# Attention on one core: the scaling of the probabilities in one GpSimd instruction for two heads, with part of it on the scalar engine

**Profile.** How to read it: one execution, slowest core, us unless ns; L and a number is a source line. 1 busy time by engine, 2 the same in 40 slices (tenths; PEclk the granted TensorE clock), 3 DMA queues, 4 the chain that set the end, 5 groups by cost and what they waited for, 6 DMA issues and landing times.

```text
span 1618.2 us, 32501 instructions
## 1 busy us (share of the span) xinstructions
PE 1511.9 (93%) x12225; PEld 1368.6 (85%) x12225; DVE 789.6 (49%) x1459; ACT 609.6 (38%) x1067; POOL 330.3 (20%) x336
## 2 busy tenths in 40 slices
PE   4899998899999999999988999997989999999996
PEld 3799996799999999889757755565949999999995
DVE  2534435666515664362132277656275663266634
ACT  3423333533323333252242266643353342233422
POOL 0011122011101112300003389951211110011120
PEclk9899999899999999999998899999989999999998
DMA  8523337333332333623963214643562333233321
GB/s 291 175 79 91 91 117 263 115 91 91 104 91 79 91 96 108 227 74 102 225 188 66 93 28 131 194 120 89 183 233 78 88 101 92 83 91 90 110 72 59
DMA packets 270472, 193.81 MB, mean 120 GB/s; under 512 B 32771, under 2 KB 236851, under 8 KB 270245
## 3 DMA queue, kind: packets, MB, share of 16 engines
q1 hardware_dynamic: 267761, 184.38, 38.1%
q10 hardware_dynamic: 2628, 8.33, 1.5%
HBM read 186.80 MB, written 10.45 MB: 122 GB/s over the span
## 4 chain that ended last, share of the span: by engine, by line
PE 77%; POOL 8%; DVE 8%; ACT 3%; SPq 2%; issue 1%; DMA 1%; DVEq 0%; ACTq 0%
PE pu L783 67%; POOL Pb L2120 8%; PE pu L719 2%; DVE x L1678 1%; PE pn L703 1%; PE pu L731 1%; PE pn L901 1%; DVE nt L1677 1%; PE pm L719 1%; DVE rstd L1645 1%; DVE nt L1658 1%; DMA xs<-in_x_prompt 1%; DVE Ss L1868 0%; DVE h_lo L1668 0%; PE pn L950 0%
## 5 line engine op out<-in xcount | busy, mean ns | idle before, releaser
L783 PE MATMUL pu<-h_hi,w_hi 128*128 128x260 f32 x2240 | 457.9, 286 | 21.0 <-DVE h_lo L1668 17.1
L783 PE MATMUL pu<-h_hi,w_lo 128*128 128x260 f32 x2240 | 454.5, 285 | 0.0
L783 PE MATMUL pu<-h_lo,w_hi 128*128 128x260 f32 x2240 | 454.4, 285 | 0.0
L783 PEld LDWEIGHTS pu<-h_hi,w_hi 128*128 128x128 f32 x2240 | 349.2, 191 | 28.1 <-issue 19.7
L783 PEld LDWEIGHTS pu<-h_hi,w_lo 128*128 128x128 f32 x2240 | 348.9, 190 | 0.0
L783 PEld LDWEIGHTS pu<-h_lo,w_hi 128*128 128x128 f32 x2240 | 348.6, 190 | 0.0
L1694 DVE TENSOR_TENSOR w_lo<-w_raw,w_hi 128x1024 fp32r<-128x1024 f32 (+1 forms) x164 | 215.7, 1316 | 245.3 <-ACT w_hi L1144 210.4
L1144 ACT ACTIVATE w_hi<-w_raw 128x1024 fp32r<-128x1024 f32 (+1 forms) x158 | 175.9, 1117 | 62.2 <-PE pu L783 62.2
L783 PE MATMUL pu<-act_hi,w_hi 128*128 128x260 f32 x832 | 167.8, 283 | 0.1
L783 PE MATMUL pu<-act_hi,w_lo 128*128 128x260 f32 x832 | 167.5, 283 | 0.0
L783 PE MATMUL pu<-act_lo,w_hi 128*128 128x260 f32 x832 | 167.3, 282 | 0.0
(11 more groups left out here) (313 smaller groups left out, 1634.4 us busy)
## 6 DMA issues: line engine op xcount, KB each, us to landing
w_raw<-in_ffn_w_up SPq DMA_DIRECT2D x88, 512.0 KB, 3.8
mw_z<-in_mod_w SPq DMA_DIRECT2D x14, 2048.0 KB, 13.0
w_raw<-in_ffn_w_down SPq DMA_DIRECT2D x32, 704.0 KB, 4.4
w_raw<-in_a_w_in SPq DMA_DIRECT2D x24, 512.0 KB, 3.7
mw_w<-in_mod_w SPq DMA_DIRECT2D x6, 2048.0 KB, 12.5
mw_h<-in_mod_w SPq DMA_DIRECT2D x4, 2048.0 KB, 11.0
w_raw<-in_w_kv SPq DMA_DIRECT2D x12, 512.0 KB, 3.6
w_raw<-in_a_w_out SPq DMA_DIRECT2D x8, 512.0 KB, 3.5
```

The lines of the kernel that those rows point to most:

```text
L783: last = mm(pu[slot][:, PSO + HALF * c:PSO + HALF * (c + 1)], w[:, k, :], h[:, k, HALF * c:HALF * (c + 1)], start=(k == 0 and w is w_hi[s] ...
```

**Starting point.**

| what | us |
|---|---|
| median of three runs | 1619.73 |
| span of the profiled execution | 1618.2 |
| first and last start of a GpSimd scaling | 922.1 and 1073.1 |
| stretch of four steps from 970.58 to 980.03 | 9.45 |
| ... TensorE busy in it | 8.82 |
| ... GpSimd busy in it | 8.50 |
| ... VectorE busy in it | 6.77 |
| ... scalar engine busy in it | 6.18 |
| GpSimd's first two scalings, as they stand on the chain that ended last | 3.12 |

**Reference program.**

```python
def masked_softmax(s, mask):
    s = jnp.where(mask, s, -jnp.inf)
    m = jnp.max(s, axis=-1, keepdims=True)
    p = jnp.exp(s - m)
    d = jnp.sum(p, axis=-1, keepdims=True)
    return p / jnp.where(d > 0, d, 1.0)
...
    o_s = ...   # selected keys:  softmax(q k_sel + bias) v_sel
    o_w = ...   # window of keys: softmax(q k_win + bias) v_win
    o = gc[..., 0:1] * o_c + gc[..., 1:2] * o_s + gc[..., 2:3] * o_w
```

**Modification.** GpSimd had two instructions a step, one for each head, each counted by `P_scaled`. Now it has one. In the steps of 128, 256 and 384 keys this is a `tensor_tensor` multiplication of both heads with the two factors broadcast along the keys. In the steps of 512 keys it is the `tensor_scalar` of head 0 alone, and head 1 is scaled by the scalar engine (`scale_long`), which stands in its program behind the exponentials of the next step and ahead of that step's `keep_t`. The buffers of the two heads now lie side by side.

```diff
@@ flip (TensorE)
-                    pe.wait_ge(S["P_scaled"], 2 * s + f + 1)
+                    if f == 1 and i == 3:
+                        pe.wait_ge(S["P_scaled_a"], s // 4 + 1)
+                    else:
+                        pe.wait_ge(S["P_scaled"], s + 1)
@@ scalar engine
+            def scale_long(s):
+                P, br, _ = place_of(s)
+                p = Pb[s % 3][:, 1, :]
+                act.wait_ge(S["cc_ready"], s + 1)
+                fn(p, p, ACT.Copy, scale=cc[(2 * P + br) % 2][:, 7:8]).then_inc(S["P_scaled_a"], 1)
...
                 if step < STEPS:
                     expo(step, 0)
                     expo(step, 1)
+                if step >= 1 and step - 1 < STEPS and place_of(step - 1)[2] == 3:
+                    scale_long(step - 1)
                 if step >= 3:
                     keep_t(step - 3)
@@ GpSimd
-                for f in range(2):
-                    p = Pb[2 * (s % 3) + f]
-                    g.tensor_scalar(p[:, 0:W], p[:, 0:W], cc[n % 2][:, 2 * i + f:2 * i + f + 1], None, ALU.mult)\
-                        .then_inc(S["P_scaled"], 1)
+                p, c = Pb[s % 3], cc[n % 2][:, 2 * i:2 * i + 2]
+                if i == 3:
+                    last = g.tensor_scalar(p[:, 0, :], p[:, 0, :], c[:, 0:1], None, ALU.mult)
+                else:
+                    last = g.tensor_tensor(p[:, :, 0:W], p[:, :, 0:W], c.unsqueeze(2).to_broadcast([128, 2, W]), ALU.mult)
+                last.then_inc(S["P_scaled"], 1)
```

More of the change, by code:

```diff
@@ L219, in decoder_step @@
         g_at = put.pos[0]
-        Pb2 = [put(f"Pb{s}", 128, 512) for s in range(4, 6)]
+        Pb2 = put("Pb2", 128, 2, 512)
         PTb = [put(f"PTb{s}", 128, 512) for s in range(2)]
@@ L226, in decoder_step @@
         Ss = [put(f"Ss{s}", 128, 512) for s in range(2)]
-        Pb = [put(f"Pb{s}", 128, 512) for s in range(4)]
+        Pb = [put(f"Pb{s}", 128, 2, 512) for s in range(2)]
         PTb += [put(f"PTb{s}", 128, 512) for s in range(2, 4)]
-        Pb += Pb2
+        Pb.append(Pb2)
         assert put.pos[0] <= n_end
@@ L387, in decoder_step @@
             H_in0 H_in1 H_in2 H_in3 q_in_sb c_sc c_sub
-            S_done S_biased P_ready PT_done PT_kept_a PT_kept_v O_done P_scaled cc_ready pair_done
+            S_done S_biased P_ready PT_done PT_kept_a PT_kept_v O_done P_scaled P_scaled_a cc_ready pair_done
             c_max c_exp c_prob c_tr c_trk vrep_done v_blk c_out c_added
@@ L988, in flip @@
                         last = nc.tensor.transpose(pm[f][:, 128 * j:128 * j + 128],
-                                                   Pb[2 * (s % 3) + f][:, 128 * j:128 * j + 128], ident[:, :])
+                                                   Pb[s % 3][:, f, 128 * j:128 * j + 128], ident[:, :])
                     last.then_inc(S["PT_done"], 1)
@@ L1453, in expo @@
                 r, c = 2 * (s % 2) + f, 8 * (n % 2) + 2 * i + f
-                fn(Pb[2 * (s % 3) + f][:, 0:W], Ss[f][:, 0:W], ACT.Exp, scale=-1.0, bias=mn[:, r:r + 1],
+                fn(Pb[s % 3][:, f, 0:W], Ss[f][:, 0:W], ACT.Exp, scale=-1.0, bias=mn[:, r:r + 1],
                    accum_out=den[:, c:c + 1]).then_inc(S["P_ready"], 1)
+            def scale_long(s):
[3 more added lines that the diff above has]
+                fn(p, p, ACT.Copy, scale=cc[(2 * P + br) % 2][:, 7:8]).then_inc(S["P_scaled_a"], 1)
             def keep_t(s):
@@ L1887, in weights_of @@
                 if s >= 8:
-                    dve.wait_ge(S["P_scaled"], 2 * (s - 7))
+                    dve.wait_ge(S["P_scaled"], s - 7)
+                    if i == 3:
+                        dve.wait_ge(S["P_scaled_a"], (s - 8) // 4 + 1)
                 ch.link(v.reciprocal(c, den[:, c0:c0 + 2]))
```

**Outcome.** The edit hardly moved the run time (+0.41%).

The changed kernel took 1626.47 us, the median of 14 runs (1623.78 to 1630.93), against 1619.14 us before (14 runs, 1615.32 to 1624.21). The ratio is 1.0041, with a 95% interval of 1.0030 to 1.0052: slower by 0.4%. The profiled execution has a span of 1623.4 us.

The account below looks back on a forecast made before the run. It took a ring of transposes, exponentials and the scalar engine's copy to bound the loop, not GpSimd. Sum: 1619.7 - 3.5 (ends) - 1.5 (loop) + 3.5 (scalar engine) = 1618 us, between 1608 and 1625.

Parts of the forecast that it names:

- a ring on the scalar engine: Steady attention loop, 9.45 us per four steps: transposes free the buffer for exponentials, the copy follows, and releases the next transposes.
- the overlap: Around the 256-key copy: scalar engine's 0.53 us idle behind it and TensorE's 0.35 us would hide part of the new scaling.
- 0.1 to 0.25 us: Part of the scalar engine's new scaling, about 0.6 us, expected to show in each stretch, 16 times: 2 to 4 us.
- GpSimd was said not to be the bound: Steady attention loop: GpSimd, busy 8.50 of 9.45 us a stretch, looks like the bound but is not.
- The prediction's 0.1 us for this relief: Steady loop: GpSimd's shorter work frees perhaps 0.1 us a stretch, where head 1 of the 384-key step comes just in time.
- Its case for a GpSimd that paces the loop: Attention loop: stretch falls to about 8.5 us, 15 us less, about 1604 us; faster by over 0.3% was given 0.28.
- The ends: First attention step and drain: GpSimd on the path, shorter scalings save about 1.5 us and some 2 us, 3.5 in all.
- the whole 0.6 us shows: Attention loop: the scalar engine's added scaling shows in full, giving 1626 us; slower by over 0.3% was given 0.18.
- The estimate of under 2.38 us for 768 columns: GpSimd's one instruction for both heads in the 384-key step: under 2.38 us, the time of 1024 columns.

**Why the prediction was wrong.**

The main cause of the loss: the scalar engine's new scaling stands ahead of a copy on which TensorE waits, and its time is paid in full. Without that scaling, and with GpSimd's one instruction in all steps, a stretch of four steps (512, 384, 256 and 128 keys) takes 9.30 us; with it 9.92 us, and 9.46 before the change. That is 0.62 us for an instruction that holds the scalar engine for 0.61. The change's GpSimd part gains 9.46 - 9.30 = 0.16 us, so 0.46 us a stretch are lost. Over the 15 stretches between the first step's transposes and the last step of 512 keys that is 6.9 us, of 7.28 measured (the first stretch lost 0.8 and not 0.46); the two ends of the attention steps gave 1.1 us back, which leaves the 6.19 us measured over the attention steps. The medians are 7.33 us apart. With the scalar engine's share alone and the old GpSimd instructions, the kernel took 1626.08 us, as slow as the changed one (1626.47).

Point by point:

- The steady loop was said to be a ring on the scalar engine: transposes free the buffer for the next exponentials, behind these comes the copy, and the copy releases the next transposes. That ring exists and was shown twice. With the copy moved ahead of the exponentials in the changed kernel the stretch fell from 9.92 to 8.53 us and the time to 1604.11 us, with TensorE busy without a gap. With a fourth buffer for the probabilities it fell to 9.53 us.
- The step that failed was the overlap, and with it the size of what shows: "0.1 to 0.25 us" of the scaling's 0.6 us, since the scalar engine idles 0.53 us behind the 256-key copy and TensorE 0.35 us ahead of the next long transposes. What showed was 0.62 us, 9.3 us over 15 stretches, where 2 to 4 had been expected. Both gaps are parts of the ring and no slack in it. The exponentials behind the copy wait for the transposes that the copy releases, because these free their buffer; the profile's label named VectorE's row extremum. Push the copy, and transposes, exponentials and the next copy all move: from the start of the 256-key copy to the start of the next exponential it was 0.89 us before and after. With a fourth buffer for the probabilities it is 0.27 us. The gap is real only for work placed in it, behind the copy: with the scaling moved there the stretch took 9.31 us, as in the loop without any scaling on the scalar engine (9.30). The kernel then took 1612.06 us, 7 us under the kernel before, of which 2.95 are shown to come from the attention steps.
- GpSimd was said not to be the bound. That was not so: it was the bound, though with only 0.16 us a stretch to be gained before the scalar engine's ring holds at 9.30. With the copy moved ahead in the kernel before, and so with that ring open, a stretch still took 9.46 us and the kernel 1620.11 us. What paces it is a ring of its own: the four scalings of the two long steps in a row (5.54 us), then the 384-key transposes, the weighted sum, the scores and the bias of the next 384-key step, and the factors of the next 512-key step (3.92 us). With the copy moved ahead and one instruction in the steps of 128 and 256 keys only, nothing changed (9.46); in those of 384 and 512 only, it was 8.64. The prediction's 0.1 us for this relief was nearly right in size, and the place it named, head 1 of the 384-key step, is on this ring; that a ring closes there it did not see. Its case for a GpSimd that paces the loop, a stretch of 8.5 us and 1604 us, did not follow either, because the scalar engine's ring held.
- The ends were put at 3.5 us and gave 1.1 (0.67 at the first step, 0.42 in the drain). At the first step GpSimd needed 1.57 us in place of two scalings one after the other, 3.12, but TensorE transposes head 0 meanwhile, so that before it had waited only 0.42 us for head 1; without that wait both heads' transposes also took 0.25 us less. In the drain, TensorE's transposes and weighted sums follow each other almost without a gap but for one wait of 0.84 us for the scalar engine's copy, there before and after, so that faster scalings shorten little.
- The case "the whole 0.6 us shows" was named at 1626 us, outside the range, and that is where the time came out. By the prediction's own terms this case adds up to less, 1619.7 - 3.5 - 1.5 + 9.6 = 1624 us; that 1626 was met is partly luck, as the ends gave 2.4 us less than their term and the loop 0.9 us more.

So two rings of nearly the same length, 9.46 and 9.30 us, lay on top of each other. The change shortened the longer one and lengthened the other to 9.92.

The Trainium skill, Perfetto Trace Analysis, section Identifying Performance Opportunities, Optimization Strategy, says that the same gap repeating on the engine that should be saturated can mean that there is not enough SBUF or PSUM for the next tile. The trace agrees, though the gap stood on the scalar engine: the 0.53 us came back in every stretch and went with a fourth buffer.

**What to carry to other kernels.**

In a software-pipelined loop like this one, a gap that repeats in every turn can be slack only for work that is put into the gap itself (0.01 us a stretch here); work put ahead of the instruction that starts it went round the ring in full (0.62 us). Before work is moved from one engine to another, write down each engine's order and each buffer's release and add up every closed ring, since shortening the longest one gains no more than its distance to the next (here 0.16 of 9.46 us). The order of two instructions on one engine can be worth more than the work saved: with the copy ahead of the exponentials the changed kernel takes 1604.11 us, a ratio of 0.9903 (0.9885 to 0.9921) to before, while the same reordering of the kernel before gave nothing (1.0000).

**What the runs showed of the hardware.**

On GpSimd the multiplication by a broadcast factor for two heads is cheaper per column than the one with a factor per partition: 612, 1039, 1466 and 1893 ns for 256, 512, 768 and 1024 columns, about 1.67 ns a column, against 603 and 1564 ns for 128 and 512 columns of `tensor_scalar`, about 2.5 ns a column. The estimate of under 2.38 us for 768 columns was far too careful: the row it came from, a subtraction of two full tensors, takes 2.38 us for 1024 columns, the broadcast form 1.89 for 1024 and 1.47 for 768.
